# Second layer's weights cast from DRAM to DRAM during the first layer; another order of the first loads; two tile sets for the state chunks of the first slab; one pair of score banks

### Which function is being tuned?

```python
def reference(x, ...):
    for i in range(DEPTH):                                   # DEPTH = 2
        h = rms_norm(x, norm1_w[i])
        proj = h @ w_in[i]                                   # 1024 -> 2564
        pa, pb, pc, pd = jnp.split(proj, IN_SPLITS, axis=-1)
        ya = gmlp_mixer(pa, ...)
        yb = ssd_mixer(pb, ...)                              # chunks of 128 tokens, state carried on
        yc = pool_mixer(pc, ...)
        yd = diff_attn_mixer(pd, ...)                        # 4 heads, two softmaxes each
        mix = jnp.concatenate([ya, yb, yc, yd], axis=-1)
        x = x + mix @ w_out[i]
        h = rms_norm(x, norm2_w[i])
        x = x + (jax.nn.silu(h @ ffn_w_gate[i]) * (h @ ffn_w_up[i])) @ ffn_w_down[i]
    return x
```

### What does the change do?

- Casts. Only the first layer's first slab casts into SBUF and stores back. The second layer's 8 mixing pieces and 24 SwiGLU pieces are cast by GpSimd's queue straight from the float32 tensors to the bfloat16 copies in DRAM, in a new stream that is paced by the gate products of slabs 1 to 3. Slabs 4 to 7 all load the copies through the sync queue.
- First loads. The input of slab 1 is loaded once the weights of mixer A have landed (before: once slab 0 was normalised), and the store-backs start once those of mixer C have landed. The small loads for the gating and pooling mixers come behind the cast of C.
- State chunks. In slab 0 the chunks alternate between two sets of scratch tiles, and their first halves run ahead of the second halves of the chunk before; slab 0's state scan may also use PSUM banks 6 and 7. In the other slabs each chunk goes through one set as before.
- Scores. One pair of banks, 0 and 1, where there were two.
- Model. Some durations of the ordering model are changed, and it holds one DMA queue for each issuing engine. The streams' steps are therefore laid down in another order throughout.

```diff
@@ -97,11 +97,12 @@
 
 def cast_mix(k):
 
-    return MIXSEQ[k][0] % 4 == 0
+
+    return MIXSEQ[k][0] == 0
 
 
 def cast_ffn(f):
-    return f // NPIECE % 4 == 0
+    return f < NPIECE
 
 
 def mix_count(k):
...
@@ -130,6 +131,15 @@
 
 def ffn_kept(f):
     return 'fh%d' % (f % NRING), 16 * (f // NRING + 1) + 16 * (f % NRING < len(EARLY))
+
+
+def mix_copied(p, name):
+
+    return mix_kept(mix_use(0, name)) if p < 4 else ('cast_m', 16 * len(MIXW))
+
+
+def ffn_copied(f):
+    return ffn_kept(f % NPIECE) if f < 4 * NPIECE else ('cast_f', 16 * NPIECE)
 
 
 def landed(e, s, sem, value):
...
@@ -203,10 +213,13 @@
 
 
 TRUNK = [(4,), (5,), (0,), (1,)]
-STATE = [(2,), (3,), (4,), (5,)]
 GATING = [(0,), (1,), (2,), (3,)]
-SCORES = [(0, 1), (2, 3)]
+SCORES = [(0, 1)]
 RESULTS = [(4, 5)]
+
+
+def state_banks(p):
+    return [(b,) for b in ((2, 3, 6, 7, 4, 5) if p == 0 else (2, 3, 4, 5))]
 
 
 def swiglu_banks(p):
...
@@ -578,12 +599,17 @@
     q = Bump(zx, 0, 8 * KB)
     z, xs, BT, CT = [q.alloc([2, 512], BF16) for _ in range(4)]
 
-    def chunk_tiles(p):
-        q = Bump(ta, 0, 8 * KB) if p else Bump(actr[:].rearrange("p j t -> p (j t)").bitcast(U8), 0, 8 * KB)
-        return (q.alloc([512], F32), q.alloc([512], F32), q.alloc([512], BF16), q.alloc([512], BF16),
+    def chunk_tiles(q, big):
+        return (big.alloc([512], F32), big.alloc([512], F32), q.alloc([512], BF16), q.alloc([512], BF16),
                 q.alloc([256], BF16), q.alloc([256], BF16), q.alloc([256], BF16))
 
-    SCR = [chunk_tiles(p) for p in range(NP)]
+    q, big = Bump(actr[:].rearrange("p j t -> p (j t)").bitcast(U8), 0, 11 * KB), Bump(sgr[:].rearrange("p a t -> p (a t)").bitcast(U8), 0, 4 * KB)
+    two = [chunk_tiles(q, q), chunk_tiles(q, big)]
+    q = Bump(ta, 0, 8 * KB)
+    one = chunk_tiles(q, q)
+    SCR = [two if p == 0 else [one, one] for p in range(NP)]
+
+    HALVES = [[(0, 0), (1, 0), (0, 1), (2, 0), (1, 1), (3, 0), (2, 1), (3, 1)] if p == 0 else [(c, h) for c in range(4) for h in range(2)] for p in range(NP)]
 
...
@@ -816,11 +841,34 @@
                     if cb + 1 < 6:
                         yield from project(cb + 1)
                     yield from conv(cb)
-                for c in range(4):
+                def new_state(n):
+                    t1, E, MT, Cdec, xdt, xdtw, Btm = SCR[p][n % 2]
+                    yield
+                    b = take(pe, s, ('by', n), state_banks(p), ('yg', n + 1))
+                    pe.wait_ge(s['xdtw'], n + 1)
+                    pe.wait_ge(s['btm'], n + 1)
+                    for hh in range(4):
+                        pe.matmul(ps[:, b, 256 + hh * 64:320 + hh * 64], Btm[:, (hh // 2) * 128:(hh // 2) * 128 + 128], xdtw[:, hh * 64:hh * 64 + 64])
+                    yield
+                    pe.wait_ge(s['mt_'], n + 1)
+                    pe.wait_ge(s['cdec'], n + 1)
+                    if n:
+                        pe.wait_ge(s['sbf'], n)
+                    for hh in range(4):
+                        o = ps[(hh % 2) * 64:(hh % 2) * 64 + 64, b, (hh // 2) * 128:(hh // 2) * 128 + 128]
+                        pe.matmul(o, xdt[:, hh * 64:hh * 64 + 64], MT[:, hh * 128:hh * 128 + 128], start=True, stop=False)
+                        m = pe.matmul(o, Sbf[:, hh * 64:hh * 64 + 64], Cdec[:, hh * 128:hh * 128 + 128], start=False, stop=True)
+                    m.then_inc(s['by_full'], 1)
+
+                for c, half in HALVES[p]:
+                    t1, E, MT, Cdec, xdt, xdtw, Btm = SCR[p][c % 2]
                     n = 4 * p + c
                     cl = slice(c * 128, c * 128 + 128)
-                    yield
-                    b = take(pe, s, ('bt', n), STATE, ('mt_', n + 1))
+                    if half:
+                        yield from new_state(n)
+                        continue
+                    yield
+                    b = take(pe, s, ('bt', n), state_banks(p), ('mt_', n + 1))
                     if c == 0:
                         pe.wait_ge(s['cv_out'], 6 * p + 6)
...
@@ -833,30 +881,14 @@
                         m = pe.matmul(ps[:, b, 256 + g * 128:384 + g * 128], BT[:, g, cl], CT[:, g, cl])
                     m.then_inc(s['bt_full'], 1)
                     yield
-                    b = take(pe, s, ('br', n), STATE, ('e_b', n + 1))
+                    b = take(pe, s, ('br', n), state_banks(p), ('e_b', n + 1))
...
@@ -1083,25 +1114,28 @@
                     if cb + 1 < 6:
                         yield from project(cb + 1)
                     yield from conv(cb)
-                for c in range(4):
-                    n = 4 * p + c
+                for c, half in HALVES[p]:
+                    t1, E, MT, Cdec, xdt, xdtw, Btm = SCR[p][c % 2]
+                    n, lag = 4 * p + c, 1 if p else 2
+                    if half:
+                        yield
+                        act.wait_ge(s['sst'], n + 1)
+                        act.copy(Sbf[:], Sst[:]).then_inc(s['sbf'], 1)
+                        continue
                     yield
                     act.wait_ge(s['xdt'], n + 1)
-                    if n:
-                        act.wait_ge(s['by_full'], n)
+                    if n >= lag:
+                        act.wait_ge(s['by_full'], n - lag + 1)
                     b = at('bt', n)
                     act.copy(Btm.rearrange("p (a n) -> p a n", a=2),
                              ps[:, b, 128:256].bitcast(BF16).rearrange("p (a n) -> p a n", a=2)).then_inc(s['btm'], 1)
                     yield
                     act.wait_ge(s['t1'], n + 1)
-                    if n:
-                        act.wait_ge(s['sm_'], n)
+                    if n >= lag:
+                        act.wait_ge(s['sm_'], n - lag + 1)
                     act.activation(E, ps[:, at('br', n), :], AF.Exp).then_inc(s['e_b'], 1)
                     yield
                     act.activation(t1, t1, AF.Exp).then_inc(s['et1'], 1)
-                    yield
-                    act.wait_ge(s['sst'], n + 1)
-                    act.copy(Sbf[:], Sst[:]).then_inc(s['sbf'], 1)
                 for hc in range(2):
                     n = 2 * p + hc
...
@@ -1451,34 +1508,18 @@
                         dve.wait_ge(s['mix_a'], 4 * p)
                         dve.wait_ge(s['mix_c'], 2 * p)
                         dve.wait_ge(s['c_h2'], 2 * p)
-                    if n:
-                        dve.wait_ge(s['by_full'], n)
+                    if n >= lag:
+                        dve.wait_ge(s['by_full'], n - lag + 1)
                     dve.tensor_tensor(h4(xdt), pt[:, 0:2, :].rearrange("p a (h d) -> p (a h) d", h=2),
                                       dt8[:, c * 4:c * 4 + 4].unsqueeze(2).to_broadcast([128, 4, 64]), ALU.mult).then_inc(s['xdt'], 1)
                     yield
                     dve.wait_ge(s['br_full'], n + 1)
-                    if n:
-                        dve.wait_ge(s['mt_'], n)
+                    if n >= lag:
+                        dve.wait_ge(s['mt_'], n - lag + 1)
                     for hh in range(4):
                         hl = slice(hh * 128, hh * 128 + 128)
                         m = dve.scalar_tensor_tensor(t1[:, hl], ps[:, at('br', n), hl], acs[:, c * 4 + hh:c * 4 + hh + 1], NEGb, ALU.subtract, ALU.add)
                     m.then_inc(s['t1'], 1)
-                    yield
-                    dve.wait_ge(s['et1'], n + 1)
-                    dve.wait_ge(s['btm'], n + 1)
-                    dve.tensor_tensor(g22(MT), g22(t1), ps[:, b, 256:512].rearrange("p (g l) -> p g l", g=2).unsqueeze(2).to_broadcast([128, 2, 2, 128]),
-                                      ALU.mult).then_inc(s['mt_'], 1)
-                    by = ps[:, at('by', n), :]
-                    yield
-                    dve.wait_ge(s['by_full'], n + 1)
-                    dve.wait_ge(s['sm_'], n + 1)
-                    if n:
-                        dve.wait_ge(s['sbf'], n)
-                    dve.tensor_tensor(Sst[:], Sm, by[:, 256:512], ALU.add).then_inc(s['sst'], 1)
-                    yield
...
@@ -1624,37 +1665,62 @@
             for k, (p, name) in LOADS:
                 if k not in EARLY and not cast_mix(k):
                     continue
-                li = p // 4
                 yield
                 if k == 1:
                     pool.dma_start(out=wdt[:], in_=wdt_d.rearrange("p (l c n) -> p l c n", l=2, c=8)).then_inc(s['wdt_in'], 16)
                     pool.dma_start(out=cB[:], in_=cb_d).then_inc(s['cb_in'], 16)
                 if k not in EARLY and k >= NMIX:
                     mix_used(pool, s, k - NMIX)
-                if name[0] == 'o':
-                    src = w_out_d[li][:, 512 * int(name[1]):512 * int(name[1]) + 512]
-                else:
-                    off, w = piece(name)
-                    src = w_in_d[li][:, off:off + w]
-                pool.dma_start(out=mview(k, [8, src.shape[1]]), in_=src.rearrange("(c p) n -> p c n", p=128)).then_inc(s[mix_count(k)[0]], 16)
-                if name == 'a':
```

(137 more changed lines are left out.)

80 lines of the change are left out of this document (40 added, 40 removed).

### Where does the old version spend its time?

How to read it: one execution, slowest core, us unless ns; L and a number is a source line. 1 busy time by engine, 2 the same in 40 slices (tenths; PEclk the granted TensorE clock), 3 DMA queues, 4 the chain that set the end, 5 groups by cost and what they waited for, 6 DMA issues and landing times.

```text
span 1901.3 us, 33530 instructions; the slowest of 8 cores (1867.8 to 1901.3 us)
## 1 busy us (share of the span) xinstructions
PE 1687.8 (89%) x10322; PEld 783.3 (41%) x10322; DVE 942.1 (50%) x1763; ACT 816.6 (43%) x1226; POOL 712.7 (37%) x883
## 2 busy tenths in 40 slices
PE   2766987998899997998989995999589999999999
PEld 0323432444344443444434442444234444444444
DVE  2465664347534575334756574356363555333433
ACT  2444442635365442673435443644146442752110
POOL 2265455444513344115365445365432540221000
PEclk9866997999999998999999997899899999999999
DMA  9942499758832269226666259487885345432644
GB/s 206 176 109 62 112 173 200 155 149 158 286 127 78 100 194 245 85 80 117 217 240 156 93 142 277 109 196 138 193 198 175 106 146 170 156 111 83 207 156 143
DMA packets 135290, 295.86 MB, mean 156 GB/s; under 512 B 7360, under 2 KB 79824, under 8 KB 128976
## 3 DMA queue, kind: packets, MB, share of 16 engines
q1 hardware_dynamic: 61200, 243.94, 38.6%
q0 software_dynamic: 73920, 49.77, 20.3%
HBM read 277.39 MB, written 66.06 MB: 181 GB/s over the span
## 4 chain that ended last, share of the span: by engine, by line
PE 69%; DMA 13%; DVE 6%; issue 5%; POOL 3%; ACT 3%; another core or an unknown queue 0%; DVEq 0%; ACTq 0%; POOLq 0%; SPq 0%
PE ps L642 42%; PE ps L947 14%; PE ps L729 4%; PE ps L714 4%; DMA s_mw<-w_in 3%; DMA s_fw<-ffn_w_up 2%; DMA s_fw<-ffn_w_down 2%; DVE s_ta L1535 2%; DMA s_fw<-ffn_w_gate 1%; DMA s_zx<-xspill 1%; DMA s_mw<-wmix 1%; PE ps L807 1%; DVE s_ta L1550 1%; DMA s_zx<-xT 1%; ACT s_tr L981 1%
## 5 line engine op out<-in xcount | busy, mean ns | idle before, releaser
L642 PE MATMUL ps<-s_h,s_fw 128*128 128x512 bf16 x2864 | 673.9, 388 | 38.4 <-DMA s_fw<-ffn_w_up 22.2
L642 PEld LDWEIGHTS ps<-s_h,s_fw 128*128 128x128 bf16 x2864 | 274.1, 99 | 361.8 <-issue 72.9
L947 PE MATMUL ps<-s_act,s_fw 128*128 128x512 bf16 x1408 | 330.4, 384 | 9.7 <-DMA s_fw<-ffn_w_down 8.8
L981 ACT ACTIVATE s_tr<-ps,s_cF 128x1024 bf16<-128x1024 f32 (+3 forms) x334 | 284.7, 889 | 122.7 <-PE ps L714 109.9
L1162 ACT ACTIVATE s_sg<-ps 128x512 f32<-128x512 f32 x176 | 104.3, 596 | 322.4 <-PE ps L642 318.6
L642 PE MATMUL ps<-s_h,s_mw 128*128 128x512 bf16 x848 | 218.6, 407 | 8.7 <-DVE s_ta L1510 2.9
L1573 DVE SCALAR_TENSOR_TENSOR s_sg<-s_sg,ps 128x512 f32<-128x512 f32 x176 | 120.5, 685 | 173.2 <-ACT s_sg L1162 172.3
L947 PEld LDWEIGHTS ps<-s_act,s_fw 128*128 128x128 bf16 x1408 | 131.8, 98 | 158.0 <-issue 17.6
L1695 POOL TENSOR_TENSOR s_tr<-s_tr,s_cB 128x256 bf16<-128x256 bf16 x128 | 87.6, 698 | 246.5 <-ACT s_tr L981 245.1
L1579 DVE SCALAR_TENSOR_TENSOR s_act<-s_sg,ps 128x512 bf16<-128x512 f32 x176 | 120.8, 686 | 111.1 <-PE ps L642 107.4
L1584 DVE TENSOR_TENSOR s_x<-s_x,ps 128x512 f32<-128x512 f32 x128 | 86.7, 684 | 146.0 <-PE ps L947 145.7
(11 more groups left out here) (211 smaller groups left out, 1938.9 us busy)
## 6 DMA issues: line engine op xcount, KB each, us to landing
s_fw<-wffn SPq DMA_DIRECT2D x72, 768.0 KB, 5.0
s_mw<-wmix SPq DMA_DIRECT2D x36, 1024.0 KB, 7.7
s_fw<-wffn SPq DMA_DIRECT2D x48, 704.0 KB, 5.3
wffn<-s_fw SPq DMA_DIRECT2D x24, 768.0 KB, 8.0
s_fw<-wffn SPq DMA_DIRECT2D x24, 512.0 KB, 4.1
s_fw<-ffn_w_down POOLq DMA_DIRECT2D x16, 704.0 KB, 11.0
wffn<-s_fw SPq DMA_DIRECT2D x16, 704.0 KB, 8.4
wmix<-s_mw SPq DMA_DIRECT2D x10, 1024.0 KB, 8.7
```

The source lines that it names most:

```text
L642: m = pe.matmul(out, lhs(k), rhs(k), start=k == 0, stop=k == 7)
L947: mm = pe.matmul(ps[:, b, :], wd[:, j, c % 2 * 128:c % 2 * 128 + 128], actr[:, j, :], start=j == 0, stop=j == n - 1)
L981: act.activation(PT[n % NPT][:, :, c0:c1], ps[:, at('s', n):at('s', n) + 2, c0:c1], AF.Exp, bias=cF[:, ali:ali + 1]).then_inc(s['exp'], 1)
```

### How fast was the old version?

| | |
|---|---|
| time, median of 3 runs | 1916.28 us (1911.16 to 1918.69) |
| profiled execution, its own time | 1902.85 us |
| its span (slowest core; fastest 1867.8) | 1901.3 us |
| TensorE busy | 1687.8 us, 89% |
| VectorE / ScalarE / GpSimd busy | 942.1 / 816.6 / 712.7 us |
| moved by DMA | 295.86 MB; HBM read 277.39 MB, written 66.06 MB |
| chain that ended last | TensorE 69%, DMA 13%, VectorE 6%, issue 5% |

### What happened to the run time?

Run time went down by 2.8%.

| | before | after |
|---|---|---|
| time, median | 1913.72 us (1910.43 to 1918.69) | 1860.55 us (1852.71 to 1878.65) |
| ratio, 95% interval | | 0.9722 (0.9653 to 0.9792) |
| profiled execution, its own time | 1902.85 us | 1852.71 us |
| its span, slowest core | 1901.3 us | 1851.2 us |
| mean granted clock, slowest core | 0.943 | 0.946 |

A forecast was written before the change was run, and what follows sets the result against it. The prediction took TensorE to set the time, with the change acting on its idle time and clock. Its terms, -18 - 9 - 9 - 8 + 7 = -37 us, gave about 1879 us, 8 times in 10 between 1848 and 1912 us.

The forecast's parts named there:

- The single pair: Attention scores, mostly in slab 0: scores can no longer be computed under an exponential, adding 7 us.
- strongest way to slower: Scores wait for exponentials; reordered streams lose 0.15 us at each of 334 units, 50 us, ending near 1929 us; slower 0.08.
- The moved casts: Second layer's first slab: casting earlier, beside slabs with room, gives back 18 us of TensorE idle time and 9 us by clock.
- The waits for cast weights in the second layer: Two thirds of 22.2 us for up-projection pieces and one third of 20.7 us for w_in: some 21 us, 18 given back.
- The clock: Second layer's first slab: a clock of 0.96 for 0.90 on 210 us of work returns 13 us, 9 counted.
- The first slab: Start and slab 0: 9 us from keeping loads and store-backs behind the casts, 8 us from two tile sets.
- the order of the first loads: At the start, slab 1's input and the store-backs kept behind the casts free 9 us of w_in waits.
- the two tile sets: Slab 0's chunks, 130 to 237 us: they work on 28.7 idle us and the clock of 0.79, gaining 8 us.

### Why the time inside the range came from other terms than the sum

**Main cause.** The kernel became 53 us faster (ratio 0.9722), and the largest part of that is the single pair of PSUM banks for the attention scores. That one line alone, on the kernel before, gave a ratio of 0.9647 (0.9630 to 0.9665), 68 us; taking it back from the finished change cost 26 us (uncertain by some 17). It acts through order: with both pairs kept, but each score made to wait for the exponential before it, the kernel before took 0.9586 of its time, 1835 us, so the freed banks are not what helps. Put on one after the other, and worked out from the ratios of those kernels times 1914 us, the parts are:

| kernel | ratio (95%) | step |
|---|---|---|
| before, with the single pair | 0.9647 (0.9630 to 0.9665) | -68 us |
| and the new ordering model | 0.9718 (0.9686 to 0.9749) | +14 us |
| and the first slab's parts | 0.9637 (0.9617 to 0.9657) | -16 us |
| and the moved casts: the whole change | 0.9722 (0.9653 to 0.9792) | +16 us |

The last step is uncertain by about 14 us either way, by the two intervals. Its sign is held up by the hole of some 30 us, which no kernel without the moved casts showed, and by the 24 us that came back once the last casts were spaced out. The parts don't add up in another order: alone on the kernel before, the moved casts gave 29 us. The reason is seen when the traces are cut at equal work, here by the number of weight loads that TensorE has started (us of the slowest core; the last load is the 10,322nd):

| weight loads | before | single pair alone | moved casts alone | whole change without the moved casts | whole change |
|---|---|---|---|---|---|
| to 1000, slab 0 | 267 | 267 | 270 | 235 | 237 |
| 1000 to 5000 | 685 | 662 | 732 | 688 | 687 |
| 5000 to 5500, the hole | 88 | 84 | 81 | 88 | 114 |
| 5500 to 7500, around slab 4 | 395 | 353 | 333 | 352 | 339 |
| 7500 to the last | 462 | 472 | 462 | 470 | 470 |

The single pair and the moved casts both shorten the stretch around slab 4, by 42 and 62 us alone, and together by 56: they work on the same lost time. The 14 us that the new ordering model costs beside the single pair lie between loads 1000 and 5000 (689 us with both, 662 with the pair alone).

**The single pair: wrong in sign.** The forecast charged it 7 us, since a score can no longer be computed under the exponential before it, and its strongest way to slower was built on it. It argued from the wait for exponentials alone. That wait did grow, from 13.3 to 15.6 us with the pair alone and to 21.3 us in the whole change, and that part of the forecast was of the right size; the 0.15 us lost at each of 334 units, from which the way to slower was reckoned, did not come. What it left out is that the order of all streams is laid down when the kernel is built. With two pairs, the attention scores of slab 3 lie in a burst of about 95 us, and other stretches are left without them; paced, they lie over some 183 us between other matmuls. Over weight loads 5500 to 6500, with casts as before, pacing the scores took TensorE's idle time from 26 to 1 us and its clock from 0.90 to 1.00: 195 us became 156. Over the span the single pair took 31 us off the idle time, and 28 us off the busy time of the same 10,322 matmuls, at a granted clock of 0.960 for 0.944 (medians of the dies). More than half of the gain lies in that one stretch; that it is the spread of the scores which fills it is argued from the order and not shown by a run of its own.

**The moved casts: right about the place, wrong about the sum.** The forecast was 27 us gained in slab 4, 18 in waits and 9 in clock, with the casts now "beside slabs that have room for them". In 1180 to 1425 us the idle time did fall from 34.8 to 5.0 us and the clock rose from 0.90 to 1.00. The waits for cast weights in the second layer were also reckoned rightly in sum: some 21 us forecast, and the trace before has, after 900 us, 19.8 us for up-projection pieces and 2.0 for w_in. But with the casts put back, and the rest of the change kept, the idle time there was 16 us at 0.97: the new order had already taken a good part of the lost time, and the moved casts added 13 us to it (352 to 339 us in the table). The room in slabs 1 to 3 depended on the order too. With only the casts moved, the kernel was 50 us behind before by the 5000th weight load, at a DMA share of 0.77 for 0.52 in 475 to 950 us; beside the single pair the moved casts cost nothing up to there (687 us against 688). What they cost beside it is the hole, 26 us in the table: three casts of down-projection pieces were issued within 11 us; GpSimd then stood for 31.0 us before the next such issue, and TensorE for 30.2 us behind it. Spacing the last four casts removed the hole and 24 us.

**The clock: right in one stretch, wrong over the span.** The stretch of slab 4 gained more than was forecast, yet the mean clock of the slowest core went from 0.943 only to 0.946 (medians of the dies: 0.944 and 0.943 before, 0.947 and 0.951 after). In the hole it was 0.50, which is the lower of its two levels, 1.2 GHz, after TensorE had been without work; once it worked again the clock went back to 1.00 (976 to 982 us). The Trainium skill, in "TensorE: Matmul & The Clock Gate", section "What's actually happening", says that a gate passes half of the pulses of a 2.4 GHz clock to an idle array and all of them to a busy one; the 0.50 in the hole and the 1.00 behind it agree.

**The first slab: right in its sum.** The forecast was 9 us from the order of the first loads and 8 us from the two tile sets, 17 us. Together they measured 16 us where the casts stayed as before, and 20 us in the finished change. The two were not tried apart, so neither term is confirmed by itself.

**The total.** 37 us were forecast and 53 us came. The time of 1860.55 us lay within 1848 to 1912 us, but by luck, through errors of opposite sign: the pair was off by 75 us when alone; the casts, reckoned as a gain of 27 us, cost 16 us on top of the rest; and the new ordering model, which the sum did not price, cost 14 us beside the single pair.

### What carries over to other kernels?

Where a static order is laid down from a model of the engines, a buffer count is also a pacing rule. Before costing a second buffer by the wait that it hides, look at how the slices of the profile share out the work of that stream: a burst followed by zeros beside stretches with idle time says that fewer buffers, or an added wait, may be faster. Casting from DRAM to DRAM moves a load's cost and does not remove it: look for a stop of the issuing engine at each issue, and try another spacing where there is one. Compare kernels by work done, so that a loss in the earlier part is not hidden by the gain in the part that was aimed at, and so that two changes which gain in the same stretch are seen to share one gain.

### What did the runs show of the hardware?

GpSimd can be held for long at an instruction that only issues a DMA, while the profile shows nothing that it waits for. In the whole change, three casts from DRAM to DRAM of 704 KB were issued at 923.91, 926.63 and 934.05 us, and the fourth issue began at 966.18 us, 31.00 us after the work before it, with the DMA engines full until then. It happened at the same piece in the kernel with the first slab put back (30.46 us), and not where the last issues were 49 us and more apart. Closeness alone does not bring it: with only the casts moved, the same four casts came 9 to 11 us apart without a stop, and at the start of the kernel six casts of w_in into SBUF were issued within 9 us without one. Nor does it need several casts under way: in the whole change with two score pairs, GpSimd stood for 20.85 us before the second of the four, 29 us behind the first and with no other cast under way. In the 24 core traces of the three kernels that have the stop, the held issue began 0.47 us after the last earlier cast had landed. What sets off such a stop stays open. The Trainium skill, in "DMA: Bandwidth & Descriptors", section "SWDGE vs HWDGE vs iDMA", says that GpSimd's own cores compute the descriptors of its DMAs and append them to rings that the DMA engines drain; the 0.83 to 1.14 us that GpSimd is busy with each such cast in the whole change agree with that.

A cast of a gate-projection piece from DRAM to DRAM took 22.9 us to land (768 KB, median), where pieces of that kind and size took 10.9 us into SBUF before, with other loads about in both cases; the store-back that it saves took 8.0 us (768 KB, median).
